# Row-tiled recurrence gates in layer 1, convolution taps spread, and the short convolution's first tap on ScalarE

### Which function is being tuned?

```python
# recurrence, for each of two directions d
xc = depthwise_conv(x, conv_w, conv_b, (LRU_CONV_WIDTH - 1, 0))          # 4 taps
xb = xc.reshape(xc.shape[:-1] + (LRU_BLOCKS, LRU_BLOCK))                 # 8 blocks of 64 channels
r = jax.nn.sigmoid(jnp.einsum("blhi,hij->blhj", xb, w_r).reshape(xc.shape) + b_r)
i = jax.nn.sigmoid(jnp.einsum("blhi,hij->blhj", xb, w_i).reshape(xc.shape) + b_i)
log_a = -LRU_C * r * jax.nn.softplus(-lam)
a = jnp.exp(log_a)
bx = jnp.sqrt(-jnp.expm1(2.0 * log_a)) * (i * xc)
# h[t] = a[t] * h[t-1] + bx[t], context first, then latent tokens
# convolution branch
y = a * jax.nn.sigmoid(b)
y = depthwise_conv(y, dw_w, dw_b, (15, 15))                              # 31 taps
```

### Which lines change?

Layer 1 takes the row-tiled form that layer 0 has. For each tile the number of gate products stays at four, each of 64 rows by 128 columns of weights; ScalarE reads the gates back in eight activations of 64 partitions in place of four of 128. The memset of the gate weights' tile goes. The first tap of the short convolution (scale and bias) goes from VectorE to ScalarE in layer 1. Of the long convolution's 62 steps in layer 1 (two multiply-adds each), eight move out of blocks 12 to 15 into blocks 16 to 29.

```diff
 CONV_AT = [12, 8]
 CONV_TAPS = [[4, 3, 2, 3, 3, 4, 3, 3, 3, 3, 4, 3, 3, 3, 3, 3, 3, 3, 3, 3],
-             [1, 1, 2, 0, 6, 7, 6, 5, 1, 2, 3, 2, 1, 3, 2, 4, 4, 1, 2, 3, 3, 3]]
+             [1, 1, 2, 0, 4, 5, 4, 3, 2, 3, 3, 3, 2, 3, 3, 4, 4, 2, 3, 3, 4, 3]]
-ROW_GATES = (0,)
+ROW_GATES = (0, 1)
...
             def gate_weights(l):
-                sp.wait_ge(*(C.at("bd_zero", l) if l not in ROW_GATES else used(last_of(BD_SLOT))))
+                sp.wait_ge(*(C.at("pv", l - 1, max(groups(l - 1))) if l else used(last_of(BD_SLOT))))
...
                     pool.wait_ge(*C.at("pv", l - 1, max(groups(l - 1))))
-                    nc.gpsimd.memset(bd[:, :, :, :], 0.0).then_inc(*C.up("bd_zero", l))
...
+            def tap0(l, t):
+
+                act.wait_ge(*C.at("evac_act", l * NB + t))
+                if t > 1:
+                    act.wait_ge(*C.at("lru_g", l, t - 2, 1))
+                for d in range(2):
+                    c = (l * 2 + d) * CT + t
+                    s = 0 if d == 0 else 2 * (LTAPS - 1)
+                    fn(lru_x(t, d), lrux[:, t, :, s:s + LAT], ACT.Identity, scale=lcw[:, c, 0:1], bias=at["lcb"][:, c:c + 1]
+                       ).then_inc(*C.up("tap0", l, t, d))
...
                 if b in LRU_ROOT[l]:
                     lru_sqrt(l, LRU_ROOT[l].index(b))
+                if l and b in LRU_TAPS[l]:
+                    tap0(l, LRU_TAPS[l].index(b))
...
-                        if k == 0:
+                        if k == 0 and l == 0:
                             V.tensor_scalar(out, x, lcw[:, c, 0:1], at["lcb"][:, c:c + 1], ALU.mult, ALU.add
                                             ).then_inc(*C.up("taps", l, t, d))
+                        elif k == 0:
+                            dve.wait_ge(*C.at("tap0", l, t, d))
```

### What does the profiler show before the change?

How to read it: one execution, slowest core, us unless ns; L and a number is a source line. 1 busy time by engine, 2 the same in 40 slices (tenths; PEclk the granted TensorE clock), 3 DMA queues, 4 the chain that set the end, 5 groups by cost and what they waited for, 6 DMA issues and landing times.

```text
span 1250.6 us, 16925 instructions
## 1 busy us (share of the span) xinstructions
PE 1211.3 (97%) x6838; PEld 975.2 (78%) x6838; DVE 794.1 (63%) x1252; ACT 555.6 (44%) x873; POOL 8.0 (1%) x10
## 2 busy tenths in 40 slices
PE   3999999999999999999999999999999999999996
PEld 1566777667677877776778888989878988899995
DVE  5444546767566676663466555696899977657554
ACT  5222446662223434454342222354765455475542
POOL 0000100000000000000100000000000000000000
PEclk9999999999999999999999999999999999999998
DMA  9999755556663354331457565443432644325542
GB/s 340 350 348 348 244 222 219 202 224 255 244 243 125 141 195 155 135 134 69 149 205 272 209 216 208 140 162 114 161 106 72 219 140 148 124 102 202 181 169 68
DMA packets 80894, 236.36 MB, mean 189 GB/s; under 512 B 9392, under 2 KB 54192, under 8 KB 59440
## 3 DMA queue, kind: packets, MB, share of 16 engines
q1 hardware_dynamic: 80816, 235.27, 53.0%
HBM read 230.54 MB, written 2.10 MB: 186 GB/s over the span
## 4 chain that ended last, share of the span: by engine, by line
PE 90%; SPq 3%; DMA 2%; DVE 2%; ACT 1%; issue 0%; DVEq 0%; ACTq 0%
PE psum_block L788 22%; PE psum_block L789 22%; PE psum_block L790 22%; PE psum_ada L628 3%; SPq L579 2%; DMA raw<-in_w_ada 2%; PE psum_ada L665 2%; PE psum_scores L870 1%; PE psum_scores L857 1%; PE psum_scores L890 1%; PE psum_scores L820 1%; PE psum_scores L716 1%; PE psum_scores L718 1%; PE psum_scores L717 1%; PE psum_block L917 1%; PE psum_misc L917 1%
## 5 line engine op out<-in xcount | busy, mean ns | idle before, releaser
L788 PE MATMUL psum_block<-h_hi,w_hi 128*128 128x256 f32 (+1 forms) x1648 | 562.5, 341 | 0.7 <-DVE h_lo L1362 0.6
L789 PE MATMUL psum_block<-h_lo,w_hi 128*128 128x256 f32 (+1 forms) x1648 | 553.4, 336 | 0.0
L790 PE MATMUL psum_block<-h_hi,w_lo 128*128 128x256 f32 (+1 forms) x1648 | 553.2, 336 | 0.0
L1370 DVE TENSOR_TENSOR w_lo<-raw,w_hi 128x1024 fp32r<-128x1024 f32 x210 | 254.8, 1224 | 323.6 <-ACT w_hi L1010 323.4
L1010 ACT ACTIVATE w_hi<-raw 128x1024 fp32r<-128x1024 f32 x210 | 220.2, 1057 | 425.4 <-PE psum_block L790 389.0
L788 PEld LDWEIGHTS psum_block<-h_hi,w_hi 128*128 128x128 f32 x1648 | 312.7, 190 | 56.3 <-issue 18.2
L789 PEld LDWEIGHTS psum_block<-h_lo,w_hi 128*128 128x128 f32 x1648 | 312.9, 190 | 33.1 <-issue 2.4
L790 PEld LDWEIGHTS psum_block<-h_hi,w_lo 128*128 128x128 f32 x1648 | 312.8, 190 | 32.5
L1639 DVE SCALAR_TENSOR_TENSOR Y<-glu,small,Y 128x512 f32<-128x512 f32 (+1 forms) x240 | 130.4, 613 | 0.0
L1177 ACT ACTIVATE T<-psum_scores,stats 128x512 f32<-128x512 f32 (+1 forms) x48 | 28.9, 615 | 46.5 <-DVE stats L1687 46.5
L1064 ACT ACTIVATE h_hi<-T,ada 128x256 fp32r<-128x256 f32 x64 | 28.4, 501 | 44.1 <-DVE T L1434 44.1
(11 more groups left out here) (215 smaller groups left out, 1199.1 us busy)
## 6 DMA issues: line engine op xcount, KB each, us to landing
raw<-in_w_blocks SPq DMA_DIRECT2D x105, 1024.0 KB, 4.9
raw<-in_w_ada SPq DMA_DIRECT2D x81, 1024.0 KB, 7.0
qreg<-in_w_blocks SPq DMA_DIRECT2D x8, 896.0 KB, 11.6
glu<-in_w_ada SPq DMA_DIRECT2D x5, 1024.0 KB, 11.7
kv<-in_w_ada SPq DMA_DIRECT2D x5, 1024.0 KB, 11.9
bd<-in_w_ada SPq DMA_DIRECT2D x5, 1024.0 KB, 11.9
Y<-in_xT SPq DMA_DIRECT2D x8, 512.0 KB, 7.8
T<-in_xT SPq DMA_DIRECT2D x16, 256.0 KB, 5.1
```

The costliest lines, as they stand in the source:

```text
L788: mm(ps[:, cols], hi, hh[:, k, t], start=(at == 0), stop=False)
L789: mm(ps[:, cols], hi, hl[:, k, t], start=False, stop=False)
L790: last = mm(ps[:, cols], lo, hh[:, k, t], start=False, stop=(at == DT - 1))
L1370: V.tensor_tensor(wl[:, u % 4, 0:n], raw_of(item)[:, cols], wh[:, u % 4, 0:n].bitcast(F32), ALU.subtract).then_inc(*C.up("lo", u))
```

### How long did it take before?

| | us |
|---|---|
| time, median of 3 runs (1253.12 to 1253.25) | 1253.25 |
| the profiled execution's own time | 1252.36 |
| its span | 1250.6 |
| TensorE matmul busy | 1211.3 (97%) |
| VectorE busy | 794.1 (63%) |
| ScalarE busy | 555.6 (44%) |
| mean granted clock | 0.994 |

### What did the forecast say?

The prediction took TensorE to bound the kernel where the change acts. A gain of 6.5 us less about 3.3 us gave 1250.0 us, range 1247.2 to 1253.0 us, with faster at 0.62, the same 0.29, slower 0.09.

### What happened to the run time?

Run time went up by 0.56%.

The changed kernel takes 1260.0 us (median of 4, 1259.3 to 1261.4) where the kernel before takes 1253.2 us: 1.0056 times as long, 95% interval 1.0045 to 1.0068. It is 6.8 us slower; 1250.0 us was forecast. The profiled execution took 1261.4 us, its span is 1259.6 us.

What follows compares the result with a forecast made beforehand.

Steps and rivals of the forecast that it cites:

- the price of the reads on ScalarE: In each layer 1 tile, eight gate activations of 64 partitions in place of four add about 3.3 us on ScalarE.
- the first tap: Two more ScalarE activations just before the gate reads, near 1.1 us, part of which fills the wait of 2.05 us.
- the gain on TensorE: Layer 1's gate products fall from 14.4 us to layer 0's 7.9 us: 6.5 us on the path, 1.6 us per tile.
- what ends last at block 9: Block 9's low-part weights, needed near 890: slack of 3 us against a delay of about 4, so 1 us of waiting.
- further waits: After block 9, TensorE waits about 1 us at block 10 and 1.5 us at block 12.
- its sum: The whole change: 6.5 us gained on TensorE less about 3.3 us, giving 1250.0 us.
- the later tiles are followed by 512-wide blocks with room enough: Behind layer 1's later tiles, the wide blocks have room enough for the delay; no size was given.
- The spread of the multiply-adds: VectorE sheds work ahead of block 16 and gets 16 multiply-adds more behind it; at most 1 us lost.
- way to the other side: ScalarE's delay passes tile to tile; with VectorE overfull from block 16, waits reach 9 us: 1255.8 us; slower given 0.09.

### Why was the prediction wrong?

The forecast was 1250.0 us, faster by 3; the measured time is 1260.0 us, slower by 6.8.

**The main cause.** Row-tiled, a gate's two halves lie in different places of PSUM, so that ScalarE reads a tile's gates in eight activations of 64 partitions instead of four of 128. An activation of 64 partitions takes as long as one of 128 (0.69 us), and the reads of a tile go from 2.3 to 5.7 us. ScalarE and VectorE work in order. The rounding of weights two blocks ahead and the releases of PSUM banks stand behind these reads, and TensorE runs dry at block 9 and around blocks 15 to 18 of layer 1. With the rest of the change kept and only the reads put back to four (half the rows of each then come from the wrong gate, so that its result is not the reference's), the kernel took 1247.4 us, 12.6 us less, and TensorE waited nowhere in the stretch. With block-diagonal products and the eight reads it took 1260.7 us, against 1253.0 us with four. The Trainium skill points the same way in "TensorEngine Tiling (Array Packing)", section "PSUM Bottleneck": tiling speeds up TensorE but not the evacuation of PSUM. The traces agree and go further: the evacuation of a tile took 3.4 us longer.

**Right: the price of the reads on ScalarE.** The forecast gave 3.3 us more per tile; measured 3.4 us.

**Right in effect: the first tap.** The forecast took two more activations on ScalarE, near 1.1 us, part of them hidden in its wait for the products. They take 1.5 us. With them the reads start 2.8 us after the start of the gate products, with the tap put back on VectorE 2.0 us, so 0.8 us shows, near what the forecast's delay of about 4 us leaves for it.

**Too large: the gain on TensorE, forecast 6.5 us from two busy times.** The kernels that differ in the form of the products (and the memset that goes with it), both with four reads, took 1253.0 and 1247.4 us: 5.6 us. Busy time is a union of overlapping matmuls with modelled ends. The distance from the start of one group of gate products to the next is the better measure: without waits it shrinks by about 1.3 us per tile (14.95 to 13.62 us, 25.20 to 23.95 us).

**Wrong: what ends last at block 9.** The forecast took the low part of block 9's weights, the half that VectorE computes, as what TensorE would need, and found 1 us of waiting: a slack of 3 us against a delay of about 4. TensorE waited 2.57 us, for the PSUM bank of block 7. VectorE releases it in a step that stands behind both halves of block 9's low part in its list and ended at 892.34, 1.5 us after the first half was done. The trace of before already had that step, at 888.21, right behind the two halves, and so a slack of 1.5 us and not 3. The delay of about 4 was met, but not by its own terms. Counted from the start of the gate products, the release came only 2.5 us later than before (13.6 and 16.1 us); the shorter products also bring TensorE to block 9 1.3 us earlier, which the forecast did not count against the slack. The further waits that it put at block 10 (1 us) and block 12 (1.5 us) did not come: from the second gates to the third and from the third to the fourth, the changed kernel takes 13.63 and 23.94 us, as the one without any wait does (13.62 and 23.95 us). Its three waits add up to 3.5 us, where its sum has 3.3.

**Wrong: "the later tiles are followed by 512-wide blocks with room enough".** This is the larger miss. Giving the last two tiles eight reads as well, after the first two, costs 7.6 us of the 12.6. The traces show how, though no run takes the chain apart. A tile's gate activations wait for the scan of the tile before, which waits for its square root on ScalarE, so the 3.4 us enter a chain through both engines: the four tiles' reads begin 0.4, 4.2, 6.3 and 8.1 us later than in the kernel before, counted from the program's start. In the kernel before, the last tile's reads began at 944.17 and the rounding behind them at 950.33; in the changed kernel at 952.28 and 961.86. The rounding is 11.5 us later, of which 1.2 us is a later start of the layer. VectorE sat idle 5.72 us for it and then had the recurrence's elementwise steps and eight multiply-adds to do before block 17's low part, for which TensorE waited 2.03 us. The room of the wide blocks was used up by then.

**Missing from the sum: the clock.** Behind the wait of 2.57 us the granted clock was 0.50, the 1.2 GHz level, for 6.0 us, and behind the one of 2.03 us it was 0.56 on average for 3.7 us. That is an estimated 6.0 x 0.50 + 3.7 x 0.44 = 4.6 us of lost work, beside 7.6 us of waits in the stretch (2.57, 1.72, 2.03, 0.51, 0.39 and 0.33). Together 12.2 us, against the 13.2 us by which this execution's stretch is longer than without the extra reads (135.17 against 121.95 us); 1 us stays open. This execution was the slowest of the four and had the lowest mean clock (0.991 against 0.993 to 0.994), so the median may hold less of that loss.

**The spread of the multiply-adds: forecast to lose at most 1 us.** It loses nothing. With four reads and block-diagonal gates, spread and first tap leave the time as it was (1253.0 against 1253.1 us). With eight reads the spread saves 5.0 us (1265.0 us with the old one); the traces suggest that it takes work off VectorE just where TensorE waits, as all three kinds of waits are longer with the old one. The first tap on ScalarE costs 1.5 us there, as it stands ahead of the reads. The forecast's way to the other side named the delay handed on from tile to tile, but held VectorE overfull from block 16 on for its partner, and ended at 1255.8 us.

### What carries over to other kernels?

Row tiling a small product saves TensorE time and can double the reads of its result: price the readers by instructions and free size, not by partitions, and count what stands behind them in their in-order lists. To find the slack of a delayed engine, list everything that the fast engine needs from it next, bank releases as well as operands, and take the tightest; then take off what the change saves the fast engine, as it will arrive that much earlier. Follow the chain that joins one tile to the next, since a delay inside it can be handed on. Where the fast engine has to idle at all, leave room in the sum for its clock as well.

### What did the runs show of the hardware?

The same wait did not always lower the clock. Three kernels do the same work up to layer 1's second gates and waited there as long at block 9. Behind a wait of 2.57 us the changed kernel's execution ran 6.0 us at a clock of 0.50 with 28 matmuls; that with the old spread, behind 2.56 us, ran the same 6.0 us at 1.00 with 49. The one with eight reads in the first two tiles alone, behind 2.57 us, lay between, at 0.63 for 4.4 us and then 0.97 (each line: stretch and length; busy us and instructions of TensorE's matmuls and weight loads, VectorE, ScalarE and GpSimd; clock; DMA share, GB/s):

```profile
892.60:897.00 4.40, 4.34 (x24) 4.38 (x25) 2.71 (x5) 3.80 (x5) 0.00 (x0) 0.63 0.69 244
897.00:900.00 3.00, 3.00 (x26) 2.92 (x24) 3.00 (x5) 2.97 (x4) 0.00 (x0) 0.97 0.01 3
```

The stretch between the first two groups of gates is 24.90, 22.17 and 23.67 us in the three, so this alone is up to 2.7 us. What decides it is not shown. The Trainium skill, in "TensorE: Matmul & The Clock Gate", Part 1, lists two levels, 1.2 and 2.4 GHz, and a count of slow matmuls at a kernel's start that varies between measurements of the same kernel. These executions, of three kernels with the same work in the stretch, vary in that way too, here behind a wait.
